# Taking out the filler matmuls behind the junction means of a two-block transformer kernel

**Profiler page.** How to read it: one execution, slowest core, us unless ns; L and a number is a source line. 1 busy time by engine, 2 the same in 40 slices (tenths; PEclk the granted TensorE clock), 3 DMA queues, 4 the chain that set the end, 5 groups by cost and what they waited for, 6 DMA issues and landing times.

```text
span 1166.4 us, 21961 instructions
## 1 busy us (share of the span) xinstructions
PE 1128.7 (97%) x9188; PEld 1102.9 (95%) x9188; DVE 764.3 (66%) x865; ACT 621.4 (53%) x765; POOL 163.0 (14%) x159
## 2 busy tenths in 40 slices
PE   7999999999999999999998999999999999999995
PEld 7999999999899999999997999999899899999995
DVE  6868776667876687866667755555776548555553
ACT  7546655555655655545555544444577856444441
POOL 1102321220021173222202000000100001000000
PEclk9999999999999999999999999999999999999998
DMA  9852455554244425655451455555263342555531
GB/s 344 310 192 104 173 205 199 185 174 151 109 147 145 150 102 181 217 180 180 179 174 44 165 187 184 186 180 180 72 217 109 109 145 104 198 186 186 185 115 37
DMA packets 28540, 192.19 MB, mean 165 GB/s; under 512 B 3352, under 2 KB 3520, under 8 KB 6080
## 3 DMA queue, kind: packets, MB, share of 16 engines
q1 hardware_dynamic: 27888, 188.18, 45.4%
q0 software_dynamic: 592, 3.16, 0.8%
HBM read 190.26 MB, written 2.63 MB: 165 GB/s over the span
## 4 chain that ended last, share of the span: by engine, by line
PE 85%; DVE 8%; ACT 3%; POOL 2%; issue 1%; DMA 0%; SPq 0%; DVEq 0%; ACTq 0%; POOLq 0%
PE wk L535 18%; PE wk L536 17%; PE wk L537 17%; PE acc L535 9%; PE acc L537 9%; PE acc L536 9%; DVE rs L1259 1%; DVE sq L1232 1%; POOL x L460 1%; PE wk L598 1%; DVE x L1238 1%; POOL o_rs L493 1%; DVE w_lo L273 1%; PE acc L879 1%; ACT region L1096 1%
## 5 line engine op out<-in xcount | busy, mean ns | idle before, releaser
L273 DVE TENSOR_TENSOR w_lo<-raw,w_hi 128x2048 fp32r<-128x2048 f32 x173 | 397.6, 2302 | 214.5 <-ACT w_hi L266 214.5
L266 ACT ACTIVATE w_hi<-raw 128x2048 fp32r<-128x2048 f32 x173 | 329.6, 1909 | 272.7 <-PE wk L537 191.8
L535 PE MATMUL wk<-a_hi,w_hi 128*128 128x256 f32 x1472 | 422.7, 287 | 6.8 <-DVE a_lo L1244 6.8
L536 PE MATMUL wk<-a_lo,w_hi 128*128 128x256 f32 x1472 | 416.4, 283 | 0.0
L537 PE MATMUL wk<-a_hi,w_lo 128*128 128x256 f32 x1472 | 416.3, 283 | 0.0
L535 PEld LDWEIGHTS wk<-a_hi,w_hi 128*128 128x128 f32 x1472 | 282.1, 192 | 12.7 <-issue 8.7
L536 PEld LDWEIGHTS wk<-a_lo,w_hi 128*128 128x128 f32 x1472 | 282.2, 192 | 0.1
L537 PEld LDWEIGHTS wk<-a_hi,w_lo 128*128 128x128 f32 x1472 | 282.2, 192 | 0.0
L535 PE MATMUL acc<-b_hi,w_hi 128*128 128x256 f32 x864 | 244.5, 283 | 0.0
L536 PE MATMUL acc<-b_lo,w_hi 128*128 128x256 f32 x864 | 244.5, 283 | 0.0
L537 PE MATMUL acc<-b_hi,w_lo 128*128 128x256 f32 x864 | 244.5, 283 | 0.0
(11 more groups left out here) (208 smaller groups left out, 1360.4 us busy)
## 6 DMA issues: line engine op xcount, KB each, us to landing
raw<-ws SPq DMA_DIRECT2D x173, 1024.0 KB, 4.8
raw<-ws SPq DMA_DIRECT2D x8, 256.0 KB, 6.3
region<-rows SPq DMA_DIRECT2D x1, 1664.0 KB, 10.2
lines_dram<-line_dram POOLq DMA_DIRECT2D x1, 1536.0 KB, 10.6
x<-xT SPq DMA_DIRECT2D x4, 256.0 KB, 5.0
bias<-lines_dram POOLq DMA_DIRECT2D x1, 1024.0 KB, 7.3
out<-x SPq DMA_DIRECT2D x4, 256.0 KB, 2.5
region<-wsT SPq DMA_DIRECT2D x1, 512.0 KB, 11.4
```

Source lines behind the costliest of these rows:

```text
L266: act.activation(w_hi[:, u % CUT, :], raw[:, u % RAW, :], ACT.Copy).then_inc(hi_ready, 1)
L273: dve.tensor_tensor(w_lo[:, u % CUT, :], raw[:, u % RAW, :], w_hi[:, u % CUT, :].bitcast(F32), ALU.subtract).then_inc(lo_ready, 1)
L535: pe.matmul(o, w, h, start=first, stop=False, skip_group_check=True)
L536: pe.matmul(o, w, l, start=False, stop=False, skip_group_check=True)
```

**Old kernel.**

| | before |
|---|---|
| time, median of 3 runs (lowest to highest) | 1169.32 us (1168.11 to 1170.45) |
| span of the profiled execution | 1166.4 us |
| TensorE (PE) busy | 1128.7 us, 97% |
| VectorE (DVE) busy | 764.3 us, 66% |
| ScalarE (ACT) busy | 621.4 us, 53% |
| GpSimd (POOL) busy | 163.0 us, 14% |
| mean granted TensorE clock | 0.995 |
| TensorE's share of the chain that ended last | 85% |

**Computes.**

```python
def first_block(...):
    h = x
    for layer in range(DEPTH):
        y = rmsnorm(h, norm_g[layer, 0])
        # layer 0: gmlp_mixer, layer 1: diff_attention
        ...
        h = h + rmsnorm(y, norm_g[layer, 1])
        y = rmsnorm(h, norm_g[layer, 2])
        y = conv_ffn(y, ffn_w_up[layer], ffn_conv_w[layer], ffn_conv_b[layer], ffn_w_down[layer])
        h = h + rmsnorm(y, norm_g[layer, 3])
    return h

def second_block(x, ...):
    for layer in range(DEPTH):
        h = rms_norm(x, mix_pre_g[layer])
        # layer 0: m = pool_mixer(...), layer 1: m = stick-breaking attention @ w_o
        ...
        x = x + rms_norm(m, mix_post_g[layer])
        h = rms_norm(x, mlp_pre_g[layer])
        x = x + rms_norm(sq_relu_mlp(h, w_up[layer], w_down[layer]), mlp_post_g[layer])
        ...
    return x
```

**Patch.** The 36 matmuls of zeros behind each of the seven means are taken out (252 matmuls), with the function that issues them, the tile `warm` and the memset that fills it. Two counts of the semaphore `consts_set` are lowered by one.

```diff
-WARM = 36
...
-        warm = sb("warm", [P, T], mybir.dt.bfloat16)
...
-            pool.memset(warm[:, :], 0.0).then_inc(consts_set, 1)
...
-            pool.wait_ge(consts_set, 6)
+            pool.wait_ge(consts_set, 5)
...
                 mm.then_inc(mean_done, 1)
-                if n != J_MLP1:
-                    keep_warm((acc if result(n) is wk else wk)[:, 1, 0:T], WARM)
...
-            def keep_warm(bank, count):
-
-
-                for _ in range(count):
-                    pe.matmul(bank, warm[:, 0:P], warm[:, :], start=True, stop=True,
-                              skip_group_check=True)
-
...
-            pe.wait_ge(consts_set, 10)
+            pe.wait_ge(consts_set, 9)
```

**Outcome.** The kernel needs nearly the same time, 0.40% more.

The changed kernel takes 1173.3 us (1172.71 to 1174.56, 5 runs) against 1169.32 us (1168.11 to 1170.45, 5 runs): a ratio of 1.0040, 95% interval 1.0028 to 1.0053, so about 4 us slower. The profiled execution spans 1171.6 us against 1166.4 before. Single executions of one kernel differ too (the kernel before, run again beside the experiments, took 1166.42 to 1170.47 us at a mean granted clock of 0.996 to 0.993), and its profiled execution is the shortest of its five, so the profiles lie further apart than the medians.

A forecast was written before the change was run, and what follows sets the result against it. At junctions the path was taken to run from the mean over root, reciprocal and tile update to the first a_lo, TensorE only waiting. Five or six clock losses of 0.75 us, about 4 us, gave 1173.5 us, range 1169.0 to 1180.0.

The forecast's parts named there:

- The fillers are off the path: At each of seven junctions: no real work waits for the fillers; removal saves nothing, 1.13 us idle becomes about 5.2 us.
- The clock falls in most junctions: Behind the means: a 5.2 us gap exceeds the 3.3 us before the end-of-program fall; five or six of seven hit.
- Half speed for 3.1 to 5 us, of which slow feeding takes up 1.2 us: First unit behind a junction: a 3.1 us stretch costs 0.3 us net, 5 us costs 1.2 us; estimate 0.75 us each.
- the 5 us taken as the longest case: Restart behind a junction: half speed for 5 us (24 matmuls), costing 1.2 us net of the slack.
- The junction ahead of the pool mixer: Not singled out: one of the seven junctions, of which five or six were to lose 0.75 us each.
- The stages between: Stages between the junctions: no loss or gain named; the whole 4 us or so was put on the junctions.
- The sum: Whole kernel: five or six junctions at 0.75 us each, about 4 us in all, giving 1173.5 us.

**Why the kernel became slower, and where the prediction held.**

The main cause: without the fillers TensorE's granted clock falls to half (1.2 of 2.4 GHz) at every one of the seven junctions, and the first unit behind the junction runs its first 3.0 to 6.1 us at half speed. In two profiles of the changed kernel the seven stages behind the means became 6.24 and 4.36 us longer together, the dense stages between them changed by at most 0.01 us, and the kernel went from 1169.32 to 1173.3 us. With 18 fillers of twice the width, which occupy TensorE for the same 4 us, the profile shows the clock falling at none of the junctions, and the kernel took 1169.31 us; with fillers behind the first three means only, those three stages were as long as before to within 0.02 us and the fifth to the seventh still lost 0.53, 0.85 and 0.48 us.

- The fillers are off the path: right. The prediction said that no real work waits for them, and that only 1.13 us of idle time would become about 5.2 us. The first real matmul starts 5.03 us after the root of the mean with and without them, so taking 252 matmuls out saved nothing, and the longer pause by itself cost nothing. A pause filled for 1 us of the 5, early or late, was no faster than one left empty (1173.78 us).

- The clock falls in most junctions: right in what it said, wrong in the reason. It fell in all seven, where five or six were forecast. The reason given was that the pause is longer than the 3.3 us after which the clock fell at the end of the program. That step failed: with 18 fillers of 256 columns the last idle stretch was 3.1 us, and the clock fell 2.05 us into it at the first junction, and 1.46 us after the real work had begun again at the sixth; with nine held back into the middle of the pause it fell 0.3 us after they had ended. What held it in these runs was TensorE occupied for 4 of the 5 us, by 36 narrow or 18 wide matmuls alike. The table for kernels in the Trainium skill ("TensorE: Matmul & The Clock Gate", section "Why this matters for your kernels") says that idle gaps between bursts of matmuls are to be kept short, or the clock drops to half. The runs agree that the gaps cost the clock, but here short gaps were not enough, since a pause with nine matmuls in its middle, and gaps of 2.35 and 1.56 us, lost it too.

- Half speed for 3.1 to 5 us, of which slow feeding takes up 1.2 us: right in the mechanism, and close in size. Matmuls start 0.21 us apart at a granted clock of 0.50 and 0.12 us at 1.00. In the first profile half speed lasted 6.1 us behind the restart at the first mean, 3.4 at the second; the 5 us taken as the longest case had no row behind it. Half of the stretch is lost, and the seven waits for GpSimd's next tile (one each 0.88 us, for 0.7 us of matmuls) give 1.2 us back: 6.1/2 - 1.2 = 1.8 us (measured 1.72) and 3.4/2 - 1.2 = 0.5 us (measured 0.56). In both profiles this sum comes within 0.15 us of the loss at five junctions; the sixth lost about 0.3 us less. The fifth lost 1.52 us with 5.7 us at half speed in one profile, and 0.75 us with 3.9 us in the other. The prediction put 0.75 us on each of five or six junctions hit; measured were 0.37 to 1.72 us at six of the seven.

- The junction ahead of the pool mixer: missed. It lost the clock like the others (0.50 in the windows behind its restart, for 5.2 us, which would cost 1.4 us by the same sum) and its stage was 0.03 us shorter. The wait that ends that stage absorbed it: it shrank by 1.3 us. The waits of TensorE for the sum behind the unit, in the kernel before and then in the changed one:

```profile
PE wk L633 <- DVE sq L1292: 1.5, 1, 1.5
```

```profile
PE wk L621 <- DVE sq L1280: 0.2, 1, 0.2
```

- The stages between: missed. The prediction had every loss and gain at the junctions. The differential attention lost 1.06 and 1.09 us in the two profiles, since the clock fell right behind its first transposes; TensorE waits there 0.7 and 1.4 us in the kernel before too, without losing the clock. The same stretch in the windows, in the kernel before and then in the changed one:

```profile
318.00:320.00 2.00, 0.88 (x8) 1.00 0.00 0
320.00:322.00 2.00, 2.00 (x19) 1.00 0.00 0
```

```profile
320.00:322.00 2.00, 0.58 (x5) 1.00 0.00 0
322.00:324.00 2.00, 2.00 (x14) 0.62 0.00 0
324.00:326.00 2.00, 2.00 (x11) 0.53 0.43 82
```

  The stick-breaking attention gave 0.70 us back in both: before, TensorE waited 0.6 us in it for a weight unit's low part, and that wait is gone once TensorE arrives later; the last 0.1 us has no row. The pool mixer loses the clock in the kernel before as well (0.69 and 0.50 in the windows from 624 to 628 us, 11.01 us long); in one profile of the changed kernel it kept it and took 9.34 us, in the other it lost it and took 11.00 us. So this 1.7 us goes with the execution, and none of these profiles ties it to the change.

- The sum: 1173.5 us was forecast and 1173.3 measured, but in part because the misses cancel. In the first profile 6.24 (junctions) + 1.06 (attention) - 0.70 (the wait given back) - 1.67 (pool mixer) = 4.93 us; in the second 4.36 + 1.09 - 0.70 - 0.01 = 4.74 us, against the 4 us that were put on the junctions alone. These are sums over the profiles, whose spans differ from the one before by 5.2 and 4.4 us; the medians differ by 4.0 us.

What stays open: why the attention stage lost the clock behind an empty pause in both profiles of the changed kernel, while the same waits kept it in the kernel before. It lost it as well with 18 narrow fillers (1.10 us) and with nine in the middle of the pause (1.09 us). It kept it with fillers behind the first three means, and also with nine fillers right behind the mean, where all seven junctions lost the clock (106.38 us against 106.37 before), so the stage's loss doesn't follow from the pause ahead of it alone. Also open is what sets the moment of the fall, which came from 0.3 us after TensorE's last work to 1.46 us after its next had begun, and what fillers of between 2 and 4 us would do: no run has them.

**What to carry to other kernels.**

Work that nobody waits for can still be worth its place: look at the granted clock behind each pause of TensorE, not only at what ends the pause. Here fillers for 4 us of the 5 us pause kept the full speed, fillers for 2 us bought about half of the loss back, fillers for 1 us bought nothing, and twice the width at half the count did as well as the full count. The price of a restart was half of the half-speed stretch less what the feeding of that stage would have made TensorE wait anyway. By that sum it would be largest where dense work follows at once, which no run here varied.

**What the runs showed of the hardware that was not expected.**

Nine matmuls of 256 columns in the middle of a 5 us pause didn't keep TensorE's clock: it fell 0.3 us after their end. The clock also fell after only 2.05 us of idle time behind eighteen, while it held for 3.3 us behind the last matmul of the program. And it can fall after the pause is over: with eighteen it once fell 1.46 us after dense matmuls had begun again at full speed.

The same kernel can keep or lose the clock in one of its stages from one execution to the next: the pool mixer took 9.34 us in one profile of the changed kernel and 11.00 us in the other, which lost the clock there. The kernel before shows the same two lengths with the same matmuls: 11.01 us with its own fillers, 9.33 us with the wide ones.
